# At each hand-over between sub-layers GpSimd sums four squares instead of eight and then waits, VectorE sums the other four in PSUM, and TensorE's total moves behind two more low parts

## The chip, the core and the metric

One NeuronCore of a Trainium2 chip runs the whole program. The metric is device time in microseconds (us) for one execution, median of three runs. TensorE multiplies matrices into PSUM; VectorE, ScalarE and GpSimd work element by element; SyncE issues the DMA transfers. Each engine takes its own instructions in order, and engines wait for each other on semaphores.

## The reference, cut to what matters

Two layers, each a chain of three sub-layers: a feed-forward network, a mixer (window attention beside a gated recurrence), a second feed-forward network. Each sub-layer starts with an RMS norm of x over 1024 features, and 512 tokens run through all of it in float32:

```python
def rms_norm(x, gain):
    xf = x.astype(jnp.float32)
    y = xf * lax.rsqrt(jnp.mean(xf * xf, axis=-1, keepdims=True) + NORM_EPS)
    return (y * gain.astype(jnp.float32)).astype(x.dtype)

for layer in range(DEPTH):
    g = norm_gains[layer]
    h = rms_norm(x, g[0])
    x = x + 0.5 * rms_norm(swiglu(h, w_ffn_in[layer, 0], w_ffn_out[layer, 0]), g[1])
    h = rms_norm(x, g[2])
    proj = h @ w_in[layer]
    ...
    x = x + rms_norm(y, g[3])
    h = rms_norm(x, g[4])
    x = x + 0.5 * rms_norm(swiglu(h, w_ffn_in[layer, 1], w_ffn_out[layer, 1]), g[5])
```

## The kernel before

**Layout.** Features lie on the 128 partitions: x is eight tiles `X[:, k, :]` (k = 0 to 7) of 128 by 512. Every float32 product is made of three matmuls with operands split into a high and a low part: high weight by high x, high weight by low x, low weight by high x (lines 760 to 762). Weights come as a stream of chunks of 128 by 1024 into the four slots of `RAW`. ScalarE copies a chunk's high part into `WHI` (`split_hi`, line 474), GpSimd subtracts it to get the low part in `WLO` (`split_lo`, line 395), and SyncE then loads the next chunk into that slot.

**The hand-over.** Between two sub-layers there is a hand-over (`pre` on each engine); there are six in all, counted here from 1. Hand-overs 2 and 5 lead into a mixer, the other four into a feed-forward network. The norm's factor `R` is applied after the first projection, so the matmuls can start on x times gain before the mean is known. ScalarE makes the high parts `HHI` (line 494) and the eight squares; VectorE makes the eight low parts `HLO` (line 1169). TensorE runs the first four chunks in `four`: the matmuls on the high parts (lines 781, 782), then four matmuls for each low part (line 789), with one total in their midst (line 810). The total multiplies `SS`, the sum of the eight squares, by a matrix of ones into bank 4. ScalarE makes `R` of it in two steps (lines 483, 485), and VectorE takes the four finished banks times `R` (line 1091). Then the next chunks can use the banks.

**The sum of squares before.** Two slots of `SQ` hold squares. GpSimd adds them up into `SS` (lines 415 and 419), and the third square waits in ScalarE for the first add, and so on. GpSimd splits chunk 3 between its first and second add, and goes on with chunk 4 after its last.

**Chunks 4, 5 and 6.** After a hand-over into a feed-forward network, ScalarE's queue holds: high part of chunk 4, the two steps of `R`, a table load (line 610), high part of chunk 5, SiLU of the first gate (line 622), the high part `UHI` of the product (line 627), the same for the second pair, and then the high part of chunk 6. VectorE in turn takes gate and up (`TMP`, `UB`), multiplies them in place (line 1208), makes the low part `ULO` (line 1212), and takes the second pair. GpSimd's low part of each chunk follows ScalarE's high part.

**Only in hand-over 1.** VectorE copies a small bias table out of PSUM behind low part 3 (`setup_bias`, line 1123). SyncE waits for it, sends it to memory (`rel_scratch`, line 347), waits until it has landed, and loads it back as `bias` (line 355); ScalarE waits for that before its first `UHI`. Behind the last low part VectorE runs eleven tiny operations (`setup_bounds`, lines 1128 to 1145) ahead of its first take.

In the quoted functions below, `act`, `pool`, `dve`, `pe` and `sp` are ScalarE, GpSimd, VectorE, TensorE and SyncE.

Of the kernel before, what the change touches and what calls it, by code (L numbers as in the profile page):

```python
# [89 lines left out]
HALF = SEQ // 2  # L90
HALVES_OF = [slice(0, HALF), slice(HALF, SEQ)]
SPLIT_TILES = 4
TOTAL_AFTER = 4

INPUT_PARTS = [(k, w) for w in HALVES_OF for k in range(SPLIT_TILES)] + \
    [(k, slice(0, SEQ)) for k in range(SPLIT_TILES, KT)]
# [1 line left out]
XT = len(INPUT_PARTS)  # L98
BATCHES = [[0], [1, 2], [3], [4], [5, 6], [7], [8, 9], [10], [11]]
TEMPS = [(5, 0), (5, 1), (7, 1), (5, 0), (5, 1), (6, 1), (5, 0), (4, 0), 6, 5, 4, 6]  # L100
LAST = 3 * DEPTH - 1


# [26 lines left out]
LAYER_SQ = 52  # L130
# [37 lines left out]
def build_program(nc, xT, stream, params, sinks, rel_bias, one_hot, masks, out):  # L168
    with ExitStack() as ctx:
        def sb(name, shape, dt=F32, scope=ctx):  # L170
            return scope.enter_context(nc.sbuf_tensor(name, shape, dt))
# [47 lines left out]
        YSQ = sb("YSQ", [P, SEQ])  # L219
        RP = sb("RP", [P, SEQ])  # L220
        ZHI = sb("ZHI", [P, KT, SEQ], F32R)
        Slog = S[:, 0:8 * WINDOW].rearrange("p (n k) -> p n k", n=8)
        Ssink = S[:, 8 * WINDOW:]
        SIGF, SIGNF, SIGQ, FG = (GATE[:, n, :] for n in range(4))
# [2 lines left out]

        pair = [ctx.enter_context(nc.psum_tensor(f"pair{n}", [P, 2 * SEQ], F32)) for n in range(2)]
        bank += [half[:, SEQ * n:SEQ * n + SEQ] for half in pair for n in range(2)]

        rel_scratch = nc.dram_tensor("rel_scratch", (CHUNK * HEADS * RELS,), F32, kind="Internal").ap()
        rel_rows = SM[0:HEADS, :, :].rearrange("p a b -> p (a b)")[:, 0:RELS]
# [136 lines left out]
        @block.gpsimd  # L369
        def _(pool):  # L370
            pool.memset(eps[:], NORM_EPS)
            pool.memset(ones[:], 1.0).then_inc(ones_ready, 1)
            pool.memset(block_ones[:], 0.0)
            pool.memset(ident[:], 0.0)
            pool.drain()
            for h in range(2):
                pool.memset(block_ones[64 * h:64 * h + 64, 64 * h:64 * h + 64], 1.0)
                pool.drain()
            pool.affine_select(out=ident[:], in_=ident[:], compare_op=ALU.not_equal, fill=1.0, base=0,
                               pattern=[[-1, P]], channel_multiplier=1)  # L380
            pool.drain()

            pool.memset(small[:, 2, 0:1], 0.0).then_inc(w_split, RAW_SLOTS)
            pool.memset(small[:, 2, 1:2], 0.0).then_inc(w_used, SPLIT_SLOTS)
            pool.memset(small[:, 2, 2:3], 0.0).then_inc(proj_free, PROJ_BANKS)
            pool.memset(small[:, 2, 3:4], 0.0).then_inc(sq_free, SQ_SLOTS)
            pool.memset(small[:, 2, 5:6], 0.0).then_inc(yh_r, 1)
            pool.memset(small[:, 2, 4:5], 0.0).then_inc(const_ready, 1)

            def split_lo(L, c, i=0, per=0, cols=CW):  # L390

                n = c % RAW_SLOTS

                pool.wait_ge(w_hi, L * LAYER_CHUNKS + i * per + (c + 1))
                pool.tensor_tensor(WLO[:, n, 0:cols], RAW[:, n, 0:cols], WHI[:, n, 0:cols], ALU.subtract)\  # L395
                    .then_inc(w_split, 1)

            def pre(L, s, c0):

                if L == 0 and s == 0:  # L400
                    for n in range(2):
                        pool.wait_ge(w_hi_first, n + 1)
                        pool.tensor_tensor(WLO[:, n, half_chunk[0]], RAW[:, n, half_chunk[0]], WHI[:, n, half_chunk[0]],
                                           ALU.subtract).then_inc(w_split_first, 1)
                        pool.wait_ge(w_hi, n + 1)
                        pool.tensor_tensor(WLO[:, n, half_chunk[1]], RAW[:, n, half_chunk[1]], WHI[:, n, half_chunk[1]],
                                           ALU.subtract).then_inc(w_split, 1)
                for n in range(2, 4) if L == 0 and s == 0 else range(3):
                    split_lo(L, c0 + n)
                for k in range(1, KT):  # L410
                    if k > 1:
                        pool.drain()
                    pool.wait_ge(sq_done, L * LAYER_SQ + (Q_PRE[s] + k + 1))
                    if k == 1:
                        pool.tensor_tensor(SS[:], SQ[:, 0, :], SQ[:, 1, :], ALU.add).then_inc(sq_free, 2)
                        if L > 0 or s > 0:
                            split_lo(L, c0 + 3)
                    else:
                        pool.tensor_tensor(SS[:], SS[:], SQ[:, k % 2, :], ALU.add).then_inc(sq_free, 1)

            def split_rest(L, c0, c1):

                with pool.Fori(0, (c1 - c0) // RAW_SLOTS) as i:
                    for n in range(RAW_SLOTS):
                        split_lo(L, c0 + n, i, RAW_SLOTS)

            for L in range(DEPTH):
                pre(L, 0, C_UP0)
                split_rest(L, C_UP0 + 4, C_KV)
                pre(L, 1, C_KV)  # L430
                for c in range(C_GROUP0, C_GROUPS + 3):
                    split_lo(L, c, cols=CW // 2 if c < C_GROUPS else CW)
                for t in range(NT):
                    it = L * NT + t

                    def ya_square():

                        pool.wait_ge(sq_done, L * LAYER_SQ + (Q_YA + t + 1))
                        pool.tensor_tensor(RP[:], RP[:], SQ[:, 0, :], ALU.add).then_inc(sq_free, 1)

                    pool.wait_ge(logit_ready, it + 1)
                    split_lo(L, C_GROUPS + 4 * t + 3)
                    pool.wait_ge(staged, it * STAGES + 3)
                    split_lo(L, C_GROUPS + 4 * t + 4)
                    if t == NT - 1:
                        ya_square()
                    pool.wait_ge(staged, it * STAGES + 6)
                    split_lo(L, C_GROUPS + 4 * t + 5)
                    if t < NT - 1:
                        pool.wait_ge(staged, it * STAGES + 7)  # L450
                        ya_square()
                        pool.wait_ge(staged, (it + 1) * STAGES + 1)
                    split_lo(L, C_GROUPS + 4 * t + 6)
                for c in range(C_OUT + 3, C_UP1):
                    split_lo(L, c)
                pre(L, 2, C_UP1)
                split_rest(L, C_UP1 + 4, LAYER_CHUNKS)
            for n, k in enumerate(POOL_TILES):
                pool.wait_ge(last_scaled, n + 1)
                pool.tensor_tensor(X[:, k, HALVES_OF[1]], X[:, k, HALVES_OF[1]], Y[:, k, HALVES_OF[1]], ALU.add)\  # L460
                    .then_inc(pool_out, 1)
# [3 lines left out]
        def _(act):  # L465
# [31 lines left out]
            def pre(L, s, c0, cols=CW):  # L497

                g = L * 3 + s
                sq = lambda k: square(L, Q_PRE[s] + k, X[:, k, :])  # L500
                if g == 0:
                    act.wait_ge(w_dma_first, 16)
                    act.activation(WHI[:, 0, half_chunk[0]], RAW[:, 0, half_chunk[0]], ACT.Copy).then_inc(w_hi_first, 1)
# [578 lines left out]
        def _(dve):  # L1082
# [64 lines left out]
            def pre(L, s):  # L1147

                g = L * 3 + s
                parts = parts_of(g)  # L1150
                for batch in BATCHES if g > 0 else []:
                    if batch[0] in (0, SPLIT_TILES):
                        dve.wait_ge(post_r, 2 * (g - 1) + batch[0] // SPLIT_TILES + 1)
                    for p in batch:
                        scaled(g - 1, p, temp(p), *parts[p])
                    dve.drain()
                    for p in batch:
                        k, w = parts[p]
                        dve.tensor_tensor(X[:, k, w], X[:, k, w], temp(p), ALU.add).then_inc(x_ready, 1)  # L1159
                    if batch[-1] == SPLIT_TILES - 1 and s == 2:  # L1160
                        dve.wait_ge(sq_done, L * LAYER_SQ + (Q_POST[1] + KT - 1))
                        dve.tensor_copy(Y[:, KT - 2, HALVES_OF[1]], bank[3][:, 0:HALF]).then_inc(proj_free, 1)
                    if batch[-1] == 2 * SPLIT_TILES - 2:
                        take_last()
                gain = par[:, L, P_GAIN + 2 * s * KT:]
                for k in range(KT):
                    p = max(p for p, part in enumerate(parts) if part[0] == k)
                    dve.wait_ge(h_hi, hi_part(g, p))
                    dve.scalar_tensor_tensor(out=HLO[:, k, :], in0=X[:, k, :], scalar=gain[:, k:k + 1],  # L1169
                                             in1=HHI[:, k, :], op0=ALU.mult, op1=ALU.subtract).then_inc(h_lo, 1)  # L1170
                    if g == 0 and k == 3:
                        setup_bias()
                if g == 0:
                    setup_bounds()
                dve.wait_ge(pre_r, g + 1)
# [328 lines left out]
```

## Time and profile before

| | |
|---|---|
| time, median of 3 runs | 1951.98 us (1951.89 to 1952.05) |
| span of the profiled execution | 1950.2 us, first to last instruction |
| TensorE matmul (PE) busy | 1921.5 us, 99% of the span |
| VectorE (DVE) busy | 694.2 us, 36% |
| ScalarE (ACT) busy | 694.0 us, 36% |
| GpSimd (POOL) busy | 870.7 us, 45% |

The span lies 1.8 us under the median; durations are read from the profiled execution, and differences are put on the median. Ends of matmuls are modelled, so that TensorE's starts are the safer numbers, and its busy share says little about how near it is to its peak.

### The profile page before, as it was taken

The numbers are of one execution on the slowest core, as the hardware profiler recorded it, in microseconds if no ns is written. First come the engines' busy times: TensorE is split into PE (matmuls) and PEld (weight loads), VectorE is DVE, ScalarE is ACT, GpSimd is POOL, SyncE is SP. The second block draws the span as 40 slices with busy tenths as digits, with TensorE's granted clock in tenths as the row PEclk, the third lists the DMA queues.
The fourth block names the chain that finished last, engine by engine and source line by source line (L and its number), as shares of the span: only waits on it lengthen the run. The fifth ranks groups of instructions, "written<-read, shape, count | busy, mean of one in ns | idle before, by whom it ended". The sixth has DMA issues, their size and how long they took to land.

```text
span 1950.2 us, 29511 instructions
## 1 busy us (share of the span) xinstructions
PE 1921.5 (99%) x11306; PEld 1580.6 (81%) x11306; DVE 694.2 (36%) x1103; ACT 694.0 (36%) x1035; POOL 870.7 (45%) x409
## 2 busy tenths in 40 slices
PE   8999999999999999999999999999999999999997
PEld 6888888877778888888888888888777788888887
DVE  5222210376666322210162222105666672222103
ACT  5323232454545323232353232224554453222221
POOL 6444454453235443444454444455422354434452
PEclk9999999999999999999999999999999999999999
DMA  5332323231212222233222323232321123222231
GB/s 180 106 107 86 107 97 110 95 99 55 67 65 74 101 97 96 97 107 109 88 97 87 107 86 105 100 99 86 108 66 56 61 81 108 97 97 97 98 110 63
DMA packets 54329, 182.82 MB, mean 94 GB/s; under 512 B 6728, under 2 KB 10344, under 8 KB 54248
## 3 DMA queue, kind: packets, MB, share of 16 engines
q1 hardware_dynamic: 54248, 181.65, 27.6%
q8 instruction: 62, 1.02, 0.2%
q14 instruction: 19, 0.16, 0.0%
HBM read 179.14 MB, written 2.49 MB: 93 GB/s over the span
## 4 chain that ended last, share of the span: by engine, by line
PE 92%; DVE 5%; DVEq 1%; ACT 1%; POOLq 0%; issue 0%; DMA 0%; SPq 0%; POOL 0%; ACTq 0%
PE bank L760 26%; PE bank L762 26%; PE bank L761 26%; PE pair L931 2%; DVE HLO L1169 2%; PE bank L789 2%; PE bank L781 2%; PE bank L782 2%; PE pair L760 1%; PE pair L762 1%; PE pair L761 1%; DVE SM L1327 1%; PE pair L810 1%; DVE X L1159 1%; DVE pair L1107 0%
## 5 line engine op out<-in xcount | busy, mean ns | idle before, releaser
L395 POOL TENSOR_TENSOR WLO<-RAW,WHI 128x1024 fp32r<-128x1024 f32 (+1 forms) x334 | 790.4, 2386 | 1016.7 <-ACT WHI L474 847.5
L761 PE MATMUL bank<-HLO,WHI 128*128 128x512 f32 (+1 forms) x1632 | 632.2, 387 | 0.0
L760 PE MATMUL bank<-HHI,WHI 128*128 128x512 f32 x1568 | 620.5, 396 | 1.2 <-DVE TMP L1091 1.0
L762 PE MATMUL bank<-HHI,WLO 128*128 128x512 f32 x1568 | 610.7, 390 | 0.0
L474 ACT ACTIVATE WHI<-RAW 128x1024 fp32r<-128x1024 f32 (+1 forms) x334 | 335.5, 1038 | 82.2 <-PE bank L762 61.6
L761 PEld LDWEIGHTS bank<-HLO,WHI 128*128 128x128 f32 x1632 | 306.6, 188 | 60.4 <-issue 0.5
L760 PEld LDWEIGHTS bank<-HHI,WHI 128*128 128x128 f32 x1568 | 294.2, 188 | 67.2 <-issue 3.2
L762 PEld LDWEIGHTS bank<-HHI,WLO 128*128 128x128 f32 x1568 | 294.3, 188 | 61.9
L760 PE MATMUL bank<-UHI,WHI 128*128 128x512 f32 x616 | 242.7, 394 | 0.0
L762 PE MATMUL bank<-UHI,WLO 128*128 128x512 f32 x616 | 241.5, 392 | 0.0
L761 PE MATMUL bank<-ULO,WHI 128*128 128x512 f32 x616 | 239.0, 388 | 0.0
L627 ACT ACTIVATE UHI<-UB 128x512 f32 (+1 forms) x88 | 55.6, 632 | 467.8 <-DVE UB L1208 467.8
L1091 DVE TENSOR_TENSOR UB<-bank,R 128x512 f32<-128x512 f32 x88 | 60.8, 691 | 372.3 <-PE bank L762 372.3
L1092 DVE COPY Y<-bank 128x512 f32<-128x512 f32 x40 | 27.6, 690 | 386.1 <-PE bank L762 363.6
L762 PEld LDWEIGHTS bank<-UHI,WLO 128*128 128x128 f32 x616 | 115.6, 188 | 27.1
L761 PEld LDWEIGHTS bank<-ULO,WHI 128*128 128x128 f32 x616 | 115.6, 188 | 25.9
L760 PEld LDWEIGHTS bank<-UHI,WHI 128*128 128x128 f32 x616 | 115.8, 188 | 23.0
L559 ACT ACTIVATE SQ<-Y 128x512 f32<-128x512 f32 x40 | 25.3, 632 | 281.2 <-DVE Y L1092 281.2
L1091 DVE TENSOR_TENSOR TMP<-bank,R 128x512 f32<-128x512 f32 x88 | 60.9, 692 | 179.0 <-PE bank L762 168.9
L622 ACT ACTIVATE TMP<-TMP 128x512 f32<-128x512 f32 x88 | 55.6, 631 | 151.9 <-DVE TMP L1091 151.8
L1212 DVE TENSOR_TENSOR ULO<-UB,UHI 128x512 f32 (+1 forms) x88 | 60.9, 692 | 80.2 <-ACT UHI L627 80.2
L781 PE MATMUL bank<-HHI,WHI 128*128 128x256 f32 (+1 forms) x272 | 84.2, 334 | 3.5 <-ACT HHI L494 3.4
(203 smaller groups left out, 1832.5 us busy)
## 6 DMA issues: line engine op xcount, KB each, us to landing
RAW<-stream SPq DMA_DIRECT2D x335, 512.0 KB, 3.7
yT<-X SPq DMA_DIRECT2D x16, 128.0 KB, 1.8
X<-xT SPq DMA_DIRECT2D x3, 512.0 KB, 8.7
RAW<-stream SPq DMA_DIRECT2D x2, 256.0 KB, 3.3
X<-xT SPq DMA_DIRECT2D x2, 256.0 KB, 4.5
bias<-rel_scratch SPq DMA_DIRECT2D x4, 128.0 KB
rel_scratch<-SM SPq DMA_DIRECT2D x1, 382.0 KB
mask_sb<-masks SPq DMA_DIRECT2D x1, 256.0 KB, 8.8
```

The costliest lines, as they stand in the source:

```text
L395: pool.tensor_tensor(WLO[:, n, 0:cols], RAW[:, n, 0:cols], WHI[:, n, 0:cols], ALU.subtract)\
L474: act.activation(WHI[:, n, 0:cols], RAW[:, n, 0:cols], ACT.Copy).then_inc(w_hi, 1)
L622: act.activation(TMP[:], TMP[:], ACT.Silu).then_inc(silu_ready, 1)
L627: act.activation(u, UB[:], ACT.Copy).then_inc(u_hi, 1)
L760: pe.matmul(dst, WHI[:, slot, lhs], rhs_hi, start=first, stop=False)
L761: pe.matmul(dst, WHI[:, slot, lhs], rhs_lo, start=False, stop=False)
L762: ins = pe.matmul(dst, WLO[:, slot, lhs], rhs_hi, start=False, stop=last)
L781: pe.matmul(bank[j][:, w], WHI[:, slot, lhs], hi[:, k, w], start=start, stop=False)
L782: pe.matmul(bank[j][:, w], WLO[:, slot, lhs], hi[:, k, w], start=False, stop=False)
L789: ins = pe.matmul(bank[j][:], WHI[:, slot, lhs], HLO[:, k, :], start=False, stop=k == KT - 1)
L1091: return dve.tensor_tensor(dst, src, R[:], ALU.mult)
L1212: dve.tensor_tensor(lo, UB[:], hi, ALU.subtract).then_inc(u_lo, 1)
```

## The change

GpSimd does all four chunk splits first, then adds only squares 0 to 3 (three adds, each from a buffer of its own: two `SQ` slots, `TMP`, `UB`), and then waits for all eight low parts before it goes on with chunk 4. Square 4 goes straight into PSUM bank 4. VectorE adds it to GpSimd's sum there after low part 2, adds squares 5, 6 and 7 after low parts 4, 5 and 6, and writes the last sum back to `SS`. TensorE's total moves from behind low part 4 to behind low part 6.

```diff
-TOTAL_AFTER = 4
+TOTAL_AFTER = 6
+POOL_SUMS = 4
...
+SUM_BANK = 4
+SUM_AFTER = {2: 4, 4: 5, 5: 6, 6: 7}
...
+        PRE_SQ = [SQ[:, 0, :], SQ[:, 1, :], TMP[:], UB[:], None, SQ[:, 0, :], SQ[:, 1, :], TMP[:]]
...
+        PRE_SQ[POOL_SUMS] = bank[SUM_BANK]
...
-                for n in range(2, 4) if L == 0 and s == 0 else range(3):
+                for n in range(2, 4) if L == 0 and s == 0 else range(4):
                     split_lo(L, c0 + n)
-                for k in range(1, KT):
+                for k in range(1, POOL_SUMS):
                     if k > 1:
                         pool.drain()
                     pool.wait_ge(sq_done, L * LAYER_SQ + (Q_PRE[s] + k + 1))
                     if k == 1:
-                        pool.tensor_tensor(SS[:], SQ[:, 0, :], SQ[:, 1, :], ALU.add).then_inc(sq_free, 2)
-                        if L > 0 or s > 0:
-                            split_lo(L, c0 + 3)
+                        pool.tensor_tensor(SS[:], PRE_SQ[0], PRE_SQ[1], ALU.add).then_inc(sq_free, 2)
                     else:
-                        pool.tensor_tensor(SS[:], SS[:], SQ[:, k % 2, :], ALU.add).then_inc(sq_free, 1)
+                        pool.tensor_tensor(SS[:], SS[:], PRE_SQ[k], ALU.add).then_inc(sq_free, 1)
+
+                pool.wait_ge(h_lo, (L * 3 + s) * KT + KT)
...
-                sq = lambda k: square(L, Q_PRE[s] + k, X[:, k, :])
+
+                def sq(k):
+
+                    if k < 2:
+                        act.wait_ge(sq_free, L * LAYER_SQ + (Q_PRE[s] + k + 1))
+                    elif k > POOL_SUMS:
+                        act.wait_ge(sq_free, L * LAYER_SQ + (Q_PRE[s] + SQ_SLOTS + (2 if k < KT - 1 else 3)))
+                    elif g == 0 and k == POOL_SUMS:
+                        act.wait_ge(setup_pe, 1)
+                    act.activation(PRE_SQ[k], X[:, k, :], ACT.Square).then_inc(sq_done, 1)
+
...
+                def sum_square(k):
+
+                    dve.drain()
+                    if k == POOL_SUMS:
+                        dve.wait_ge(sq_free, L * LAYER_SQ + (Q_PRE[s] + SQ_SLOTS + POOL_SUMS))
+                    dve.wait_ge(sq_done, L * LAYER_SQ + (Q_PRE[s] + k + 1))
+                    in0, in1 = (SS[:], bank[SUM_BANK]) if k == POOL_SUMS else (bank[SUM_BANK], PRE_SQ[k])
+                    dve.tensor_tensor(SS[:] if k == KT - 1 else bank[SUM_BANK], in0, in1, ALU.add).then_inc(sq_free, 1)
+
                 for k in range(KT):
...
+                    if k in SUM_AFTER:
+                        sum_square(SUM_AFTER[k])
```

VectorE's queue at hand-over 1, before (`HLO` is a low part, `pair1` holds the small bias table, `lbw` and `lb_all` belong to `setup_bounds`):

```order
L1169 SCALAR_TENSOR_TENSOR HLO<-X,par,HHI 128x512 [waits h_hi] x3
L1123 COPY SM<-pair1 8x191 [waits setup_pe]
L1169 SCALAR_TENSOR_TENSOR HLO<-X,par,HHI 128x512 [waits h_hi] x4
L1128 TENSOR_TENSOR lbw<-lbw 128x4 [waits setup_act]
L1130 RECIPROCAL lbw<-lbw 128x4
```

VectorE's queue at the same place, now (`pair0` is the pair of banks whose first half is bank 4):

```order
L1194 SCALAR_TENSOR_TENSOR HLO<-X,par,HHI 128x512 [waits h_hi] x2
L1189 TENSOR_TENSOR pair0<-SS,pair0 128x512 [waits sq_done,sq_free]
L1194 SCALAR_TENSOR_TENSOR HLO<-X,par,HHI 128x512 [waits h_hi]
L1138 COPY SM<-pair1 8x191 [waits setup_pe]
L1194 SCALAR_TENSOR_TENSOR HLO<-X,par,HHI 128x512 [waits h_hi]
L1189 TENSOR_TENSOR pair0<-pair0,SQ 128x512 [waits sq_done]
L1194 SCALAR_TENSOR_TENSOR HLO<-X,par,HHI 128x512 [waits h_hi]
L1189 TENSOR_TENSOR pair0<-pair0,SQ 128x512 [waits sq_done]
L1194 SCALAR_TENSOR_TENSOR HLO<-X,par,HHI 128x512 [waits h_hi]
L1189 TENSOR_TENSOR SS<-pair0,TMP 128x512 [waits sq_done]
L1194 SCALAR_TENSOR_TENSOR HLO<-X,par,HHI 128x512 [waits h_hi]
L1143 TENSOR_TENSOR lbw<-lbw 128x4 [waits setup_act]
```

Four adds came in between the low parts; low part 3, the copy of the bias table and all that follows now stand behind an add that waits for GpSimd and for square 4.

TensorE's queue at hand-over 1, before (low parts, the total, low parts):

```order
L789 MATMUL bank<-HLO,WHI 128x512 x20
L810 MATMUL pair<-SS,ones 128x512
L789 MATMUL bank<-HLO,WHI 128x512 x12
L889 UNCONDITIONAL_BRANCH
L889 ISA
```

TensorE's queue at the same place, now:

```order
L804 MATMUL bank<-HLO,WHI 128x512 x28
L825 MATMUL pair<-SS,ones 128x512
L804 MATMUL bank<-HLO,WHI 128x512 x4
L904 UNCONDITIONAL_BRANCH
L904 ISA
```

The total moved behind eight more matmuls, at all six hand-overs.

## Rows read from the trace of the kernel before

**Rows 1.** Page, the chain that ended last: shares of the span by engine.

```profile
PE 92%; DVE 5%; DVEq 1%; ACT 1%; POOLq 0%; issue 0%; DMA 0%; SPq 0%; POOL 0%; ACTq 0%
```

**Rows 2.** TensorE in order of time, hand-over 3: start, us, line, operation, [idle<-releaser].

```profile
624.62 4.70 PE L789 MATMUL bank<-HLO,WHI 128*128 128x512 f32 x20
629.15 1.02 PE L810 MATMUL pair<-SS,ones 128*128 128x512 f32 x2
...
632.21 2.11 PE L789 MATMUL bank<-HLO,WHI 128*128 128x512 f32 x8 [1.10 <-DVE HLO L1169]
634.56 0.49 PE L760 MATMUL bank<-HHI,WHI 128*128 128x512 f32 x1 [0.24 <-DVE TMP L1091]
...
645.58 0.39 PE L760 MATMUL bank<-HHI,WHI 128*128 128x512 f32 x1
```

**Rows 3.** VectorE in order of time, hand-over 3.

```profile
619.77 13.04 DVE L1169 SCALAR_TENSOR_TENSOR HLO<-X,par,HHI 128x512 fp32r<-128x512 f32 x8
633.74 0.69 DVE L1091 TENSOR_TENSOR TMP<-bank,R 128x512 f32<-128x512 f32 x1 [0.92 <-PE bank L789]
```

**Rows 4.** GpSimd in order of time, hand-over 3.

```profile
642.25 4.75 POOL L395 TENSOR_TENSOR WLO<-RAW,WHI 128x1024 fp32r<-128x1024 f32 x2 [5.81 <-ACT WHI L474]
```

**Rows 5.** The low parts' line, all 48: ns min/median/max, first and last start.

```profile
L1169 DVE SCALAR_TENSOR_TENSOR HLO<-X,par,HHI x48: 737/1774/2857, 6.6 to 1596.6; 128x512 fp32r<-128x512 f32 x48
```

**Rows 6.** ScalarE in order of time, hand-over 3.

```profile
630.97 0.63 ACT L485 ACTIVATE R<-R 128x512 f32<-128x512 f32 x1
...
637.03 0.63 ACT L627 ACTIVATE UHI<-UB 128x512 fp32r<-128x512 f32 x1 [1.93 <-DVE UB L1208]
```

**Rows 7.** TensorE in order of time, hand-overs 2 and 5.

```profile
393.36 4.70 PE L789 MATMUL bank<-HLO,WHI 128*128 128x512 f32 x20
...
402.02 0.50 PE L760 MATMUL bank<-HHI,WHI 128*128 128x512 f32 x1
...
1358.03 4.70 PE L789 MATMUL bank<-HLO,WHI 128*128 128x512 f32 x20
...
1366.53 0.50 PE L760 MATMUL bank<-HHI,WHI 128*128 128x512 f32 x1
```

**Rows 8.** VectorE in order of time, hand-over 2.

```profile
400.68 0.11 DVE L1220 MEMSET kT<- 128x64 f32 x1 [0.45 <-ACT R L485]
...
401.28 0.69 DVE L1091 TENSOR_TENSOR kT<-bank,R 128x512 f32<-128x512 f32 x1 [0.41 <-PE bank L789]
```

**Rows 9.** TensorE in order of time, hand-over 1.

```profile
24.20 4.69 PE L789 MATMUL bank<-HLO,WHI 128*128 128x512 f32 x20
30.86 1.73 PE L810 MATMUL pair<-SS,ones 128*128 128x512 f32 x2 [1.97 <-POOL SS L419]
...
36.63 0.49 PE L760 MATMUL bank<-HHI,WHI 128*128 128x512 f32 x1 [0.25 <-DVE TMP L1091]
```

**Rows 10.** Two windows: us, busy by engine (PE, PEld, DVE, ACT, POOL), granted clock, DMA share, GB/s.

```profile
5.00:10.00 5.00, 3.42 (x16) 2.44 (x15) 2.16 (x5) 2.22 (x4) 1.71 (x2) 1.00 0.89 312
...
31.30:34.60 3.30, 3.30 (x8) 2.05 (x7) 0.00 (x0) 1.88 (x3) 1.81 (x1) 0.50 0.50 120
```

**Rows 11.** GpSimd, then VectorE (`setup_bounds`), in order of time, hand-over 1.

```profile
19.89 1.37 POOL L415 TENSOR_TENSOR SS<-SQ 128x512 f32<-128x512 f32 x1 [0.99 <-ACT SQ L479]
...
26.45 0.15 DVE L1136 TENSOR_TENSOR lbw<-lbw 128x4 f32<-128x4 f32 x1
26.68 1.30 DVE L1138 TENSOR_TENSOR lb_all<-lbw 128x4 f32<-128x4 f32 x1
```

**Rows 12.** SyncE's queue in order of time, hand-over 1.

```profile
20.58 0.46 SPq L347 DMA_DIRECT2D rel_scratch<-SM  x1
31.03 2.57 SPq L355 DMA_DIRECT2D bias<-rel_scratch  x4
```

**Rows 13.** DMA packets by size, from 22 to 24 us, then from 36 to 38 us.

```profile
DMA packets 208, 0.71 MB, mean 354 GB/s; under 512 B 38, under 2 KB 38, under 8 KB 207
...
DMA packets 88, 0.30 MB, mean 150 GB/s; under 512 B 15, under 2 KB 15, under 8 KB 88
```

## The prediction

> **What bounds the kernel now.** I read the chain that ended last first: 92% of it is TensorE and 5% VectorE [rows 1]. TensorE hardly ever pauses, so that an edit elsewhere moves the time only where TensorE stands still because of it. Then I read the six hand-overs in order of time, since only they change, and looked for the gap ahead of each TensorE row and the name in its bracket.
>
> Into a feed-forward network (hand-over 3 here; 4 and 6 read alike) TensorE meets two gaps: 1.10 us before the last eight low-part matmuls, waiting for a low part, and 0.24 us before the next chunk, waiting for VectorE's first take [rows 2]. The first gap is VectorE against GpSimd: a low part alone takes 0.74 us, the median is 1.77 [rows 5], and eight took 13.04 [rows 3]. The clearest case is in hand-over 1, where a tiny add of two SBUF tiles took 0.15 us and the next of its kind, beside GpSimd's adds, 1.30 [rows 11]. The last eight low-part matmuls begin at 632.21, after `R` is complete at 631.60 [rows 2, 6]. So `R` has time to spare there, for the take at least.
>
> In hand-overs 2 and 5 TensorE does not wait for low parts. In hand-over 1 it waits 1.97 us for GpSimd's sum, and then runs 3.3 us at a granted clock of 0.50, the lower of its two levels [rows 9, 10].
>
> **The low parts: a small gain.** With GpSimd's adds ended before low part 1, VectorE needs some 8 x 0.74 + 4 x 0.69 = 8.7 us for low parts and adds (an add that reads or writes PSUM does not stand in the trace; I take 0.69, the take's, which also reads one PSUM operand; half or double that would leave the result) [rows 3, 5]. From 619.77, with half a microsecond for GpSimd's last early add, that is done at 629.0. TensorE would reach the total at 630.96 (below): no wait for a sum or a low part is left in hand-overs 2 to 6. The bound of the gain is the 1.10.
>
> **The later total: a cost.** Twenty low-part matmuls take 629.15 - 624.62 = 4.53 us, 0.2265 each [rows 2]. Twenty-eight take 6.34. So the total starts at 624.62 + 6.34 = 630.96 rather than 629.15. From its start to the end of `R` it took 631.60 - 629.15 = 2.45 [rows 2, 6], so `R` comes at 633.41. The four matmuls behind the total end long before. Now `R` is late, and TensorE waits for it and the take: 0.07 from `R`, 0.69, and 0.13 to the first matmul [rows 2, 3]. That is 634.30 against 634.56 before: 0.26 gained of the 1.10.
>
> **What is late next: chunk 6.** Chunks 5 and 6 are split behind `R`: table load, chunk 5 in ScalarE and GpSimd, SiLU, the product, which GpSimd's split of chunk 5 holds up, two high parts, chunk 6. GpSimd's two splits from 642.25 take 4.75; the first, chunk 6, ends at 644.63, which is `R` + 13.03 [rows 4, 6]. It held for the four hand-overs of this kind. TensorE began chunk 6 at 645.58, 11.02 after its restart [rows 2], so 0.95 was to spare. After the change `R` + 13.03 is 646.44, and TensorE starts at about 646.54 (0.1 for the semaphore), though ready at 634.30 + 11.02 = 645.32. Net +0.96 in each of three hand-overs: **+2.9**. Chunk 7 follows 2.4 later and is due 5.5 after chunk 6, so it ends there.
>
> **Hand-overs 2 and 5.** No 1.10 was lost there, and the total moves back all the same. `R` is at 393.36 + 6.34 + 2.45 = 402.15. VectorE then clears two small pieces (0.11 each) and takes: 0.2 + 0.69, and 0.1 to TensorE, at 403.1 against 402.02: +1.1 [rows 7, 8]. Hand-over 5: 1358.03 + 6.34 + 2.45 + 1.0 = 1367.8 against 1366.53: +1.3 [rows 7]. Together **+2.4**. The chunks behind are not held by `R` alone, and I price nothing further.
>
> **Hand-over 1.** The new order puts an add that waits for GpSimd ahead of low part 3. GpSimd's adds begin at 19.89, and three of about 1.4 end at 24.1 [rows 11]. Then VectorE: the add (24.8), four low parts, the small copy and three adds, to 30.2; the last low part 30.9. TensorE gets to the total at 24.20 + 6.34 = 30.54 [rows 9], so the 1.97 wait goes, and `R` is at 33.0. But behind low part 7 stand the eleven operations of `setup_bounds`. They lay under the wait before. GpSimd's split of chunk 4 (2.4 us, from [rows 4]), which now waits for low part 7 too, starts with them and holds the third of them until 33.3; the rest at about 0.15 each ends near 34.3 [rows 11]. Take and restart: 35.1 against 36.63, 1.5 gained. TensorE has then stood still for 2.5 us, more than the 1.97 after which the clock was 0.50 for 3.3 us [rows 9, 10]. I let it fall again: half of 3.3 is 1.65, and chunk 6 starts 1.65 + 11.02 after the restart, at 47.8, against 36.63 + 11.02 = 47.65. **+0.1**; with the clock up, chunk 6 is due at 46.1 by TensorE and by `R` alike, **-1.5**.
>
> The Trainium skill (TensorE: Matmul & The Clock Gate, Why this matters for your kernels) puts the idle gap that costs the clock higher than any gap here. By that rule the clock stays up and the sum is 1.6 lower. The trace disagrees: 0.50 after 1.97 us, so I keep the fall as the likelier.
>
> SyncE also waits for the copy of the bias table, now near 26. Before, it waited 10.45 us for that transfer [rows 12], partly behind weight chunks, as the window from 22 to 24 us holds none of its packets (191 floats each) yet [rows 13]. Then come four issues, 2.57, and all had landed 2.4 after (no packet of their 128 floats from 36 us on [rows 12, 13]). That gives 38 without the queue and 41.4 with all of the 10.45. `UHI` needs it at `R` + 5.43 = 38.4 [rows 6]. So it costs between nothing and 3.0 of chunk 6's supply, at most 1.4 past the 47.8. I take nothing, since the queue ahead is gone.
>
> **Sum.** 2.9 + 2.4 + 0.1 = +5.4 on a span of 1950.2, and the 1.8 between span and median stays: **1957.4 us**, 0.27% slower.
>
> **Rivals.**
> - *The clock stays up in hand-over 1*, the skill's rule above: +2.9 + 2.4 - 1.5 = +3.8, **1955.8**. For it: the gap is only somewhat longer than 1.97. Against: that one row. Chance 0.17.
> - *Chunk 6 is not late*, the side on which it isn't slower: if ScalarE or GpSimd handled chunk 5 less than 0.95 + 0.2 later, or the product escaped the hold, the three hand-overs gain 0.26 each: -0.8 + 2.4 + 0.1 = +1.7, **1953.7**. It decides at a supply 1.1 us shorter. Against: the same 13.03 four times. Chance 0.14.
> - *That, and hand-over 1 goes smoothly* (clock up, `setup_bounds` not held, restart at 33.9): -0.8 + 2.4 - 2.7 = -1.1, **1950.9**. Chance 0.06.
> - *The clock falls in hand-overs 2 and 5 too*, where the gap grows to about 1.4: two times up to 1.65 more, **1960.7**. Against: from 5 to 10 us TensorE was idle for 1.58 us in all and the clock stayed at 1.00 [rows 10]. Or the bias is late: +1.4. Chance 0.13.
> - The forecast has the rest, 0.50.
>
> **How the numbers follow.** A measurement of this kernel tells 0.2%, 3.9 us, from no change: 1948.1 to 1955.9. The forecast's own range is 1956.2 to 1958.6, by the parts that I rounded. From 1953.2 to 1960.3 about 8 in 10 are held: the forecast, the first rival, most of the second and half of the fourth. Slower: 0.48 of the forecast, half of the first rival, all of the fourth, 0.69; faster by over 3.9 us needs more than all gaps that go, 0.03; the rest, 0.28, is no change.
>
> **What would show it.** VectorE's low parts near 0.74 us in hand-overs 2 to 6, with no TensorE row waiting for `HLO`. TensorE's gap after the last low part about 1.4 us, released by the take, in hand-overs 2 to 6. A gap of about 1.1 us at chunk 6, released by `WLO`, in hand-overs 3, 4 and 6. In hand-over 1 no wait for `SS`, a gap near 2.5 us behind `setup_bounds`, and a clock of 0.50 after it. I am wrong if chunk 6's split ends less than 12 us after `R`, or if `R` comes less than 2.4 us after the total.

## The result, and the profile after

The changed kernel takes 1958.57 us (median of five runs, 1958.44 to 1959.14) against 1951.98 before (five runs beside it): 1.0036 times as long, 95% interval 1.0025 to 1.0047, slower by 6.6 us. Forecast were 1957.4 and a range from 1953.2 to 1960.3. The profiled execution spans 1956.7 us against 1950.2.

The page's rows for the engines say little: TensorE's busy time is that of before, VectorE and GpSimd do less (694.2 and 870.7 us before).

```profile
PE 1920.8 (98%) x11306; PEld 1581.3 (81%) x11306; DVE 676.3 (35%) x1127; ACT 691.3 (35%) x1035; POOL 834.4 (43%) x385
...
PE 88%; DVE 4%; issue 3%; POOL 2%; DVEq 1%; ACT 1%; DMA 0%; SPq 0%; POOLq 0%; ACTq 0%
```

TensorE's share of the chain that ended last fell from 92% to 88% [rows 1]. Where it stands still is read in order of time. Hand-over 3, TensorE (start, us, line, operation, [idle<-releaser]):

```profile
626.72 6.51 PE L804 MATMUL bank<-HLO,WHI 128*128 128x512 f32 x28
633.06 1.02 PE L825 MATMUL pair<-SS,ones 128*128 128x512 f32 x2
...
636.37 0.49 PE L775 MATMUL bank<-HHI,WHI 128*128 128x512 f32 x1 [1.35 <-DVE TMP L1106]
...
648.61 0.50 PE L775 MATMUL bank<-HHI,WHI 128*128 128x512 f32 x1 [1.05 <-POOL WLO L400]
648.94 0.40 PE L776 MATMUL bank<-HLO,WHI 128*128 128x512 f32 x1
649.18 0.39 PE L777 MATMUL bank<-HHI,WLO 128*128 128x512 f32 x1
```

Beside [rows 2]: no wait for a low part is left. A gap of 1.35 us ahead of the restart, released by the take, stands in place of 1.10 and 0.24, and one of 1.05 us, released by GpSimd's split, ahead of chunk 6, where there was none. In hand-over 2, where TensorE restarted at 402.02 without a gap [rows 7], there is now one too:

```profile
403.28 0.50 PE L775 MATMUL bank<-HHI,WHI 128*128 128x512 f32 x1 [1.36 <-DVE kT L1106]
```

The other engines at hand-over 3: VectorE's low parts, all 48 and two of hand-over 3 with an add between them; `R`; GpSimd's split of chunk 6.

```profile
L1194 DVE SCALAR_TENSOR_TENSOR HLO<-X,par,HHI x48: 728/743/1300, 6.4 to 1598.1; 128x512 fp32r<-128x512 f32 x48
```

```profile
627.37 0.74 DVE L1194 SCALAR_TENSOR_TENSOR HLO<-X,par,HHI 128x512 fp32r<-128x512 f32 x1
628.21 0.70 DVE L1189 TENSOR_TENSOR pair<-pair,SQ 128x512 f32<-128x512 f32 x1
628.82 0.74 DVE L1194 SCALAR_TENSOR_TENSOR HLO<-X,par,HHI 128x512 fp32r<-128x512 f32 x1
```

```profile
634.88 0.63 ACT L490 ACTIVATE R<-R 128x512 f32<-128x512 f32 x1
```

```profile
646.17 2.38 POOL L400 TENSOR_TENSOR WLO<-RAW,WHI 128x1024 fp32r<-128x1024 f32 x1 [5.81 <-ACT WHI L479]
```

The median low part fell from 1774 ns to 743 [rows 5]. An add with one operand in PSUM takes 0.70. `R` is complete at 635.51, which is 2.45 after the total, and the split ends at 648.55, `R` + 13.04.

**Where the 6.5 us lie.** For each hand-over I take the time from the first low-part matmul to the restart (2 and 5) or to chunk 6's first matmul (the others), after minus before; for the mixer of layer 0 that from the restart of hand-over 2 to the first low part of hand-over 3. The starts of chunk 6 of before that [rows 2] doesn't hold are 47.62, 1012.29 and 1610.09.

| stretch | forecast | measured |
|---|---|---|
| hand-over 1: 23.58 against 23.42 | +0.1 | +0.16 |
| hand-over 2: 9.66 against 8.66 | +1.1 | +1.00 |
| mixer of layer 0: 223.44 against 222.60 | 0 | +0.84 |
| hand-over 3: 21.89 against 20.96 | +0.96 | +0.93 |
| hand-over 4: 21.87 against 20.95 | +0.96 | +0.92 |
| hand-over 5: 9.66 against 8.50 | +1.3 | +1.16 |
| hand-over 6: 21.89 against 20.95 | +0.96 | +0.94 |
| all else | 0 | +0.55 |

Of the last line 0.1 to 0.2 lies behind each of the four new gaps ahead of chunk 6, up to the next hand-over or the end; part of that is the first matmul after the gap, which takes 0.33 us to the next where the second takes 0.24 (648.61, 648.94, 649.18 above). Each kernel's stretches are read from one profiled execution, and in that of the kernel before the clock fell in hand-over 1 [rows 10]; more on that below. Two lines want a closer look: hand-over 1, which came out near the forecast by another way, and the mixer, which the change does not touch.

**Hand-over 1** of the changed kernel: TensorE, then GpSimd's split of chunk 4, VectorE (`setup_bounds` and its first take), ScalarE and SyncE's queue, and then a window behind the restart (us, busy by engine PE, PEld, DVE, ACT, POOL, granted clock, DMA share, GB/s).

```profile
24.16 6.51 PE L804 MATMUL bank<-HLO,WHI 128*128 128x512 f32 x28
30.50 1.02 PE L825 MATMUL pair<-SS,ones 128*128 128x512 f32 x2
...
35.12 0.49 PE L775 MATMUL bank<-HHI,WHI 128*128 128x512 f32 x1 [2.67 <-DVE TMP L1106]
...
47.74 0.50 PE L775 MATMUL bank<-HHI,WHI 128*128 128x512 f32 x1 [1.44 <-POOL WLO L400]
```

```profile
30.89 2.37 POOL L400 TENSOR_TENSOR WLO<-RAW,WHI 128x1024 fp32r<-128x1024 f32 x1 [6.87 <-DVE HLO L1194]
```

```profile
31.05 2.24 DVE L1147 TENSOR_TENSOR lbw<-lbw 128x4 f32<-128x4 f32 x1
...
34.30 0.68 DVE L1106 TENSOR_TENSOR TMP<-bank,R 128x512 f32<-128x512 f32 x1
```

```profile
40.09 0.63 ACT L642 ACTIVATE UHI<-UB 128x512 fp32r<-128x512 f32 x1 [4.25 <-DMA bias<-rel_scratch]
```

```profile
25.69 0.35 SPq L352 DMA_DIRECT2D rel_scratch<-SM  x1
35.00 2.57 SPq L360 DMA_DIRECT2D bias<-rel_scratch  x4
```

```profile
35.10:38.50 3.40, 3.38 (x15) 2.80 (x16) 2.95 (x2) 0.74 (x2) 2.41 (x1) 1.00 0.46 117
```

The total at 30.50, the tiny operation held for 2.24 us by GpSimd's split, and the restart at 35.12 are as forecast. Behind the gap of 2.67 us the clock stayed at 1.00, though, the upper level (2.4 GHz); and the first `UHI` waited for the bias table until 40.09, `R` + 7.14 (`R` at 32.95) instead of `R` + 5.43. SyncE waited 9.3 us for the transfer (25.69 to 35.00) and not just the part of 10.45 that I had put down to the queue.

**The mixer of layer 0.** VectorE at two places 74 us apart, both at predicated copies, then TensorE at both places:

```profile
430.02 2.72 DVE L1354 COPY_PREDICATED SM<-mask_sb,pair 128x512 f32<-128x512 uint32 x2 [0.50 <-issue]
...
502.54 1.34 DVE L1354 COPY_PREDICATED SM<-mask_sb,pair 128x512 f32<-128x512 uint32 x1
504.32 1.31 DVE L1354 COPY_PREDICATED SM<-mask_sb,pair 128x512 f32<-128x512 uint32 x1 [0.44 <-issue]
```

```profile
432.80 0.69 PE L946 MATMUL pair<-QE,KE 64*64 64x64 f32 x32 [0.95 <-DVE SM L1354]
...
505.68 0.69 PE L946 MATMUL pair<-QE,KE 64*64 64x64 f32 x32 [0.90 <-DVE SM L1354]
```

VectorE stands for 0.50 and 0.44 us where it waits for nothing that the profile shows ("issue"), and TensorE, which needs those copies, for 0.95 and 0.90; before, its gaps there were 0.53 and 0.54. From 429.6 to 431.4 us, and again from 504.0 to 505.8, the only packet of all DMA queues is one of 8 KB in the instruction queue:

```profile
q14 instruction: 1, 0.01, 1.4%
...
q14 instruction: 1, 0.01, 1.5%
```

The packet starts some 0.7 us behind the end of the stop, so that it stands beside it and is not shown to be what VectorE waits for. Before, that queue moves nothing from 428 to 432 or from 500 to 506 us. Counting all of VectorE's records (drains included) from its first, numbered 0, the two held copies are 398 and 526, 128 apart, and the change has put 18 records ahead of each.

### The profile page after: what moved, and what is told of

The parts are those of the page before. It is cut to its first block, busy times and chain, and to the rows that moved or that the text cites. A ratio compares the mean times of both kernels' runs of the same rounds, so it can differ in the third digit from the quotient of the medians.

```text
span 1956.7 us, 29519 instructions
## 1 busy us (share of the span) xinstructions
PE 1920.8 (98%) x11306; PEld 1581.3 (81%) x11306; DVE 676.3 (35%) x1127; ACT 691.3 (35%) x1035; POOL 834.4 (43%) x385
## 4 chain that ended last, share of the span: by engine, by line
PE 88%; DVE 4%; issue 3%; POOL 2%; DVEq 1%; ACT 1%; DMA 0%; SPq 0%; POOLq 0%; ACTq 0%
PE bank L775 26%; PE bank L777 25%; PE bank L776 25%; PE pair L946 2%; POOL WLO L400 1%; PE bank L796 1%; PE bank L797 1%; PE bank L804 1%; PE pair L775 1%; PE pair L777 1%; PE pair L776 1%; DVE SM L1354 1%; DVE X L1174 1%; DVEq L1184 1%; DVE pair L1122 1%
## 5 line engine op out<-in xcount | busy, mean ns | idle before, releaser
L1239 DVE TENSOR_TENSOR ULO<-UB,UHI 128x512 f32 (+1 forms) x88 | 65.8, 747 | 81.9 <-ACT UHI L642 81.9
```

The costliest lines, as they stand in the source:

```text
L1239: dve.tensor_tensor(lo, UB[:], hi, ALU.subtract).then_inc(u_lo, 1)
```

## The experiments

My theory at this point: the later total costs, the shorter low parts give part of it back; chunk 6's supply behind `R` makes the rest; in hand-over 1 the bias table decides; and the mixer's stops come from where instructions stand in VectorE's stream. Rivals: the low parts or the adds themselves cost time; GpSimd's new wait does; the mixer's stops come from something that the hand-over leaves late. Each experiment is compared with the kernel before on the same chip, which took 1951.60, 1951.64 or 1951.84 us there. The changed kernel itself was timed only once, beside 1951.98, so that a difference against its 1958.57 can be off by up to 0.4 us for the chip.

**The total back behind low part 4** in the changed kernel:

```diff
-TOTAL_AFTER = 6
+TOTAL_AFTER = 4
```

> The changed kernel with the total back behind low part 4; adds, waits and buffers as changed. Theory (the later total is the cost): R comes back to its old place after the first low part, so hand-overs 2 and 5 return to before (about -1.1 each against the changed kernel). In hand-overs 3, 4 and 6 the low parts no longer hold TensorE and chunk 6 follows R by 13.1 us, 1.8 us earlier than now: about 0.85 faster than before at each. Hand-over 1 stays at about +0.1 by its bias table. Sum against before: -2.5 us, near 1949.5. Rival (the adds on VectorE or GpSimd's wait are the cost): the time stays within 2 us of the changed kernel's 1958.6. Sign in the trace: SS complete before TensorE reaches the total in hand-overs 2 to 6.

Measured 1950.91 us, 0.9996 of before (0.9987 to 1.0005): the later total is what makes the changed kernel slow, by 7.7 us, and the adds, the early sums and the wait together leave the time where it was. In the traces hand-overs 2 and 5 take 1.23 us less than in the changed kernel, and 3, 4 and 6 1.79 less, which makes 7.8. Hand-over 3 of this kernel, TensorE:

```profile
625.03 4.70 PE L804 MATMUL bank<-HLO,WHI 128*128 128x512 f32 x20
629.57 1.02 PE L825 MATMUL pair<-SS,ones 128*128 128x512 f32 x2
630.02 3.33 PE L804 MATMUL bank<-HLO,WHI 128*128 128x512 f32 x12
633.61 0.49 PE L775 MATMUL bank<-HHI,WHI 128*128 128x512 f32 x1 [0.26 <-DVE TMP L1106]
...
645.13 0.50 PE L775 MATMUL bank<-HHI,WHI 128*128 128x512 f32 x1 [0.34 <-POOL WLO L400]
```

From the first low part to chunk 6 it takes 20.10 us (20.96 before): the 1.10 is gained, and a gap of 0.34 ahead of chunk 6, whose split ends at `R` + 13.06, takes part of it back. Of the miss against the expected time 0.8 is the mixer's: its gaps are 0.91 and 0.89 here too.

**The total behind low part 6 in the kernel before**, nothing else:

```diff
-TOTAL_AFTER = 4
+TOTAL_AFTER = 6
```

> The kernel before with one number changed: the total behind low part 6; GpSimd still adds all eight squares. Theory: R is late by the same eight matmuls, and in hand-overs 3, 4 and 6 by the 1.1 us wait for low part 6 on top, since that wait now stands ahead of the total: chunk 6 about 3.1 us later at each; hand-overs 2 and 5 about 1.1 later each; hand-over 1 loses its wait for the sum (the clock may stay up) and gains about 1. Sum +10 us, near 1962, slower than the changed kernel. Rival (the later total costs nothing, the adds do): within 2 us of 1952.

Measured 1966.81 us, 1.0078 (1.0065 to 1.0092). Hand-over 3, TensorE:

```profile
632.05 1.20 PE L789 MATMUL bank<-HLO,WHI 128*128 128x512 f32 x4 [1.58 <-DVE HLO L1169]
633.09 1.02 PE L810 MATMUL pair<-SS,ones 128*128 128x512 f32 x2
```

The total now stands behind low part 6, which VectorE, slowed by GpSimd's adds, delivers at 632.05; before, that wait lay under the making of `R`. From the first low part to chunk 6 it is 24.15 us, 3.2 more than before, where the changed kernel has 21.89. The late total needs the quick low parts, and without them it costs 15 us instead of 7.7. Of the 5 us above the expected 1962, 1.5 lies in hand-over 4, where the clock fell in this execution, and 1.1 in hand-over 5, where TensorE waits 0.50 for a low part; the rest I can't place. In the mixer the gaps are 0.52 and 0.54, as before.

**Chunk 5 ahead of `R`** in the changed kernel (hand-overs into a feed-forward network):

```diff
                 split_hi(L, c0 + 4, cols=cols)
+                if s != 1:
+                    split_hi(L, c0 + 5)
                 act.wait_ge(pre_sum, g + 1)
...
-                        elif b == 0:
-                            split_hi(L, c0 + 5)
```

> The changed kernel with ScalarE's high part of chunk 5 moved ahead of its wait for the total, in the four hand-overs into a feed-forward network. Theory (chunk 6 waits because it stands R plus 13 us behind a queue that holds chunk 5): ScalarE's 1.06 us and GpSimd's hold on the product leave the path, chunk 6's split ends about 10.4 us after R, and TensorE no longer waits at chunk 6 in hand-overs 3, 4 and 6: -1.05 each, about -3.2 against the changed kernel, near 1955.4; hand-over 1 stays, as it waits for the bias table. Rival (chunk 6 is late for its DMA or for GpSimd's wait): no change, 1958.6.

Measured 1957.11 us, 1.0029 (1.0018 to 1.0039). The step is right: chunk 6 is split at `R` + 10.3, the gap ahead of it is gone in hand-overs 3, 4 and 6, which take 1.23, 0.95 and 1.23 less. Hand-over 1 took 1.7 back: GpSimd splits chunks 4 and 5 back to back over `setup_bounds`, and two of its tiny operations are held:

```profile
30.34 2.23 DVE L1147 TENSOR_TENSOR lbw<-lbw 128x4 f32<-128x4 f32 x1
...
32.72 2.15 DVE L1150 TENSOR_TENSOR lb_all<-lbw 128x4 f32<-128x4 f32 x1
```

TensorE stands for 4.64 us there, and then the clock is 0.50. With that the time missed the expected 1955.4.

**The copy of the bias table ahead of VectorE's first add**, in the changed kernel:

```diff
                 for k in range(KT):
...
+                    if g == 0 and k == 2:
+                        setup_bias()
                     if k in SUM_AFTER:
                         sum_square(SUM_AFTER[k])
-                    if g == 0 and k == 3:
-                        setup_bias()
```

> The changed kernel with VectorE's copy of the small bias table moved ahead of its first add of a square, so that SyncE sends it at about 20.5 us as before and not at 25.7. Theory (hand-over 1 lost its gain because the first UHI waited for the bias table, at 40.09 instead of R plus 5.43 = 38.4): UHI is not held, chunk 6 is there at about 46.1, and TensorE begins it at 46.2 instead of 47.7: -1.5 us against the changed kernel, near 1957.1. Rival (the bias table is off the path, VectorE's setup operations set the restart and with it chunk 6): no change.

Measured 1957.53 us, 1.0029 (1.0018 to 1.004). `UHI` is at `R` + 5.40 again (37.77), and chunk 6's split at `R` + 13.03, so that the table was what held it. The transfer, issued at 18.76, still took 11.4 us until SyncE went on at 30.20. In the profiled execution the clock fell behind the gap of 2.43, and chunk 6 came at 46.94, by TensorE's own pace, so that this execution shows only 0.2 of the expected 1.5 in hand-over 1.

**The same, with `setup_bounds` out of hand-over 1**, at the end of the first network's loop:

```diff
-                if g == 0:
-                    setup_bounds()
                 dve.wait_ge(pre_r, g + 1)
...
                     body(i, False)
+                if L == 0 and s == 0:
+                    setup_bounds()
                 down(L, s, c1, j1, DOWN_CHUNKS)
```

> The changed kernel, with the copy of the bias table ahead of the first VectorE add and setup_bounds moved out of hand-over 1, to the end of the first feed-forward network's loop; the total stays behind low part 6. My theory: then hand-over 1 reads like 3, 4 and 6: total near 30.4, R near 32.9, a gap of about 1.35 us ahead of a restart at 33.8 (35.12 in the changed kernel), chunk 6 at R + 13.1, 46.0, behind a gap of about 1.05, instead of 47.74; all else as in the changed kernel. 1956.7 us. If the clock falls in hand-over 1, its 1.65 us take up the gap at chunk 6 and some 0.6 more: 1957.3. Rival: chunk 6 of hand-over 1 is late for another reason than the bias table, and stays near 47.7: 1958.4.

Measured 1957.01 us, 1.0027 (1.0017 to 1.0038). TensorE, hand-over 1:

```profile
29.94 1.02 PE L825 MATMUL pair<-SS,ones 128*128 128x512 f32 x2
...
33.25 0.49 PE L775 MATMUL bank<-HHI,WHI 128*128 128x512 f32 x1 [1.36 <-DVE TMP L1106]
...
45.47 0.50 PE L775 MATMUL bank<-HHI,WHI 128*128 128x512 f32 x1 [1.06 <-POOL WLO L400]
```

It reads like hand-over 3, as expected, from the first low part (23.59) to chunk 6 in 21.88 us instead of 23.58. So the bias table and `setup_bounds` together made all that was particular about hand-over 1.

**Without GpSimd's wait for the low parts**, in the changed kernel:

```diff
-                pool.wait_ge(h_lo, (L * 3 + s) * KT + KT)
```

> The changed kernel, but GpSimd goes on with chunk 4 without waiting for the eight low parts. My theory: this wait neither costs nor brings anything in this kernel. In hand-over 3 the high part of chunk 4 is ready at 629.85, so the split would run from there to 632.3 and hold low part 7, which TensorE needs only behind the total, at about 634; chunk 4 is not what TensorE waits for. In hand-over 1 the split would run from 27.3 to 29.7 under low parts 5 and 6, the total would come about 1.2 us later, setup_bounds would run free of it, and the restart would be near 34.9 instead of 35.12, with chunk 6 still held by the bias table. 1958.5 us, between 1957.5 and 1959.5. Rival: the wait is what gives VectorE its short low parts in time. Then low parts 5 to 7 of about 2 us in every hand-over, the total later by half a microsecond or more in each, 1961.5 or more.

Measured 1958.36 us, 1.0034 (1.0022 to 1.0046): the wait is free, and it buys nothing. In hand-overs 3, 4 and 6 the last low part alone is held (2.65 us); in hand-over 3 it ends at 632.45, ahead of TensorE's total at 632.64, and it is needed only behind that. In hand-over 1 the split of chunk 4 now runs from 27.16 to 29.79, and VectorE shows what it holds:

```profile
27.63 0.70 DVE L1187 TENSOR_TENSOR pair<-pair,SQ 128x512 f32<-128x512 f32 x1
28.23 2.10 DVE L1192 SCALAR_TENSOR_TENSOR HLO<-X,par,HHI 128x512 fp32r<-128x512 f32 x1
```

The add that reads PSUM and one SBUF tile takes its 0.70 under the split; the low part, which reads two SBUF tiles, waits for the split's end. The Trainium skill (SBUF — State Buffer, Who interferes with whom) says that VectorE shares its second pair of SBUF ports with GpSimd under an exclusive lock; the trace agrees, with these two rows.

**18 more instructions at VectorE's start, in the kernel before** (9 pairs; in the changed kernel below 2 pairs):

```diff
             dve.drain()
+            for n in range(9):
+                dve.memset(small[:, 2, 6:7], 0.0)
+                dve.drain()
             for L in range(DEPTH):
```

> The kernel before with 18 more instructions on VectorE at its start (nine tiny clears of one unused number for each partition, each with a drain), where VectorE waits anyway. In the changed kernel VectorE stands still for 0.50 us ahead of its instruction 398 (the predicated copy of the first mixer) and 0.44 us ahead of its instruction 526, 128 later, each time beside an 8192-byte instruction transfer, and TensorE's gaps there are 0.95 and 0.90 instead of 0.53 and 0.54. The change has put 18 more VectorE instructions ahead of that place. Theory: it is the place of the instruction in VectorE's stream that makes these stops, nothing that the hand-over does. So this kernel, whose hand-overs are those of before, shows the same two stops at the same two copies, gaps of about 0.95 and 0.90 near 431 and 504, and takes about 0.8 us more: 1952.4 where before takes 1951.6. Rival: the late work of the new hand-overs makes them (a buffer or a DMA that comes later). Then the gaps stay at 0.53 and 0.54 and the time is that of before.

VectorE and TensorE in the padded kernel of before, whose hand-overs are untouched:

```profile
427.69 2.71 DVE L1327 COPY_PREDICATED SM<-mask_sb,pair 128x512 f32<-128x512 uint32 x2 [0.48 <-issue]
...
501.98 1.30 DVE L1327 COPY_PREDICATED SM<-mask_sb,pair 128x512 f32<-128x512 uint32 x1 [0.45 <-issue]
```

```profile
430.46 0.69 PE L931 MATMUL pair<-QE,KE 64*64 64x64 f32 x32 [0.91 <-DVE SM L1327]
...
503.34 0.69 PE L931 MATMUL pair<-QE,KE 64*64 64x64 f32 x32 [0.90 <-DVE SM L1327]
```

The same two stops, at the same two copies, and TensorE's gaps with them: the place in the stream makes them. The stretch from the restart of hand-over 2 to the first low part of hand-over 3 takes 223.44 us here, as in the changed kernel (222.60 before). The time, 1952.62 us, 1.0004 (0.9995 to 1.0013), is up by about what was expected, but within what can be told apart.

**4 more instructions at VectorE's start, in the changed kernel:**

> The changed kernel with 4 more VectorE instructions at its start (two such clears, each with a drain). Theory: the first stop moves from the predicated copy to the operation four earlier (at 428.56), which waits 1.23 us anyway, and is hidden; TensorE's gap near 432 is 0.55 again. The second moves from the second predicated copy to an operation four earlier that waits for nothing (at 501.70), and stays in the chain: the gap near 505 stays at about 0.9. The time falls by 0.4: 1958.1 if the changed kernel takes 1958.5. Rival, as before: both gaps stay at 0.95 and 0.90.

Measured 1957.67 us, 1.0031 (1.002 to 1.0043). The first gap is 0.52 again, as expected; the second too (0.54), which I had not expected. The operation four earlier waits for nothing, yet VectorE lost no time there. The instruction queue's packet has moved, to 496.89 us, ahead of a wait of 1.63 us of VectorE for TensorE two records before that operation; a stop could lie under that wait, but no row shows it. The rival falls either way, and the stretch between hand-overs 2 and 3 is 222.65.

**All four moves together**: the changed kernel with the total behind low part 4, chunk 5 ahead of `R`, and the two moves of hand-over 1.

> The changed kernel with four edits: the total back behind low part 4; chunk 5's high part ahead of R in hand-overs 1, 3, 4 and 6; the copy of the bias table ahead of the first VectorE add; and setup_bounds out of hand-over 1, to the end of the first feed-forward network's loop. My theory: against the run with the total alone (1950.9) hand-overs 3, 4 and 6 gain about 0.35 each, since chunk 6 no longer comes after its turn; in hand-over 1 R comes near 32.4, the restart near 33.4, chunk 6 at 44.4 instead of 47.35: 1946.9 us. If the clock falls behind the gap of hand-over 1, chunk 6 there starts at 46.0: 1948.5. Rival: the bias table and setup_bounds were not what held hand-over 1; chunk 6 there stays near 47, and the time at 1949.9 or above.

Measured 1945.65 us, 0.9969 (0.9957 to 0.9981): 6.0 us faster than before, some 12.9 faster than the changed kernel. The three moves without the change were not run, so how much of the 6.0 they would bring in the kernel before is open. TensorE, hand-over 1:

```profile
29.40 1.12 PE L825 MATMUL pair<-SS,ones 128*128 128x512 f32 x2 [0.96 <-DVE SS L1189]
...
33.55 0.49 PE L775 MATMUL bank<-HHI,WHI 128*128 128x512 f32 x1 [0.26 <-DVE TMP L1106]
```

Chunk 6 follows at 44.56 without a gap. Against the run with the total alone, hand-overs 3, 4 and 6 gave 0.52 each rather than 0.35, and hand-over 1 gave 2.7 to chunk 6; about another 1 us came in the stretches behind the gaps that went, which I had not counted.

**The same with the 4 instructions more:**

> The fastest kernel so far (total behind low part 4, chunk 5, bias table and setup_bounds moved; 1945.65 in the call before) with the 4 more VectorE instructions at its start. If the two stops of the first mixer are a matter of the place in VectorE's stream, as the two padded kernels showed, the gaps near 427 and 500 fall from 0.90 and 0.88 to about 0.53 each: 1944.9. Otherwise 1945.7.

Measured 1945.66 us, 0.9967 (0.9955 to 0.9979). Both gaps are 0.54, as expected, and the stretch from hand-over 2 to 3 is 0.7 shorter. The expected 1944.9 was not reached, though: the span, 1943.1 against 1943.4, shows less than half of the 0.7, and the median none.

## Why the prediction was right

- **The low parts.** Right: 0.74 us each, the add at 0.70 beside the 0.69 that I took; no wait for a low part or a sum from hand-over 2 on. The run with the total alone shows what it is worth when `R` isn't late: 0.86 in each of hand-overs 3, 4 and 6, after the 0.34 that chunk 6 takes back.
- **The later total.** Right: 30.50 against 30.54 forecast in hand-over 1; `R` 2.45 later than the total; a gap of 1.35 or 1.36 in hand-overs 2 to 6. The 0.07 from `R` to the take stands in none of the rows that the sum names for it; from `R` to the restart it took 0.86 (635.51 to 636.37), where the sum has 0.89.
- **Chunk 6.** Right: the gap of about 1.1 and `R` + 13.04. Moving chunk 5 ahead of `R` removed it, so it was chunk 5 behind the late `R` that made it.
- **Hand-overs 2 and 5.** The mechanism right, the sum 0.24 too high: from `R` to the restart it took 0.86 here too, where the sum has 1.0.
- **Hand-over 1** came out at +0.16 for +0.1 by two errors of equal size, which is luck. "I let it fall again", 1.65: the clock did not fall in the profiled execution. "I take nothing, since the queue ahead is gone": the bias table came as late after its issue as before, but for 1.1 us, and held `UHI` for 1.7. The queue ahead was not the larger part of it: issued at 25 us the table took 9.3 us in all five runs that did so, where the sum's 38 leaves it 7.0. The run without it and `setup_bounds` shows that nothing else was in the way.
- **Missing from the sum:** 0.84 us in the mixer by the change of places in VectorE's stream, and 0.55 elsewhere, mostly behind the new gaps. With these the forecast would have been 1958.8.
- **The rivals.** The clock staying up was the case, but the table filled its place; the fourth rival had named the late table, at +1.4 on top of the fall. "Chunk 6 is not late" did not happen: the gap stands in all of hand-overs 3, 4 and 6.

Open: when the clock falls. In the profiled executions it was 0.50 behind gaps of 1.97 (before, hand-over 1), 1.58, 2.43, 2.70 and 4.64 us, and 1.00 behind 1.95 (before with 18 instructions, hand-over 1 as before) and 2.67 (changed). The rows for 2.43, 1.58 (the total late in the kernel before, hand-over 4), and then 1.58 once more (the same run, hand-over 3):

```profile
35.30:38.60 3.30, 3.30 (x9) 2.54 (x8) 2.60 (x2) 0.63 (x1) 1.90 (x1) 0.50 0.27 84
```

```profile
1002.40:1005.70 3.30, 3.30 (x7) 1.89 (x6) 0.30 (x1) 0.00 (x0) 0.00 (x0) 0.50 0.50 159
...
632.10:635.40 3.30, 2.94 (x10) 1.75 (x10) 0.56 (x1) 1.19 (x2) 0.00 (x0) 1.00 0.46 159
```

The Trainium skill (TensorE: Matmul & The Clock Gate, Why this matters for your kernels) names the gap's length; by that rule only the 4.64 would have cost the clock. The traces disagree, and the gap ahead of the restart alone does not decide: the same 1.58 us, behind the same work, was followed by either level. What else decides was not found, so a forecast of one fall is worth little more than a coin.

This bears on the measured +0.16 of hand-over 1 as well. The kernel before with 18 instructions more runs the same hand-over without the fall (TensorE, then the window of [rows 10]):

```profile
30.74 1.12 PE L810 MATMUL pair<-SS,ones 128*128 128x512 f32 x2 [1.95 <-POOL SS L419]
...
34.89 0.49 PE L760 MATMUL bank<-HHI,WHI 128*128 128x512 f32 x1 [0.26 <-DVE TMP L1091]
...
46.41 0.50 PE L760 MATMUL bank<-HHI,WHI 128*128 128x512 f32 x1 [0.33 <-POOL WLO L395]
```

```profile
31.30:34.60 3.30, 3.30 (x14) 2.23 (x12) 0.54 (x1) 2.61 (x3) 1.73 (x1) 1.00 0.25 56
```

From its first low part (24.10) it takes 10.79 us to the restart and 22.31 to chunk 6, against 12.43 and 23.42 with the fall. So a fall costs 1.64 at the restart, as the prediction had it, but only 1.11 at chunk 6, whose split is not ready before `R` + 13.05 either way; and against a kernel before whose clock stays up, hand-over 1 of the changed kernel is 1.27 longer and not 0.16. The kernel before does both: of its 21 executions beside the first four experiments, the seven with a mean granted clock of 0.997 took 1952.06 to 1952.61 us, the fourteen with 0.998 or 0.999 took 1950.75 to 1951.94. That fits a fall more or less, though the mean holds more than this hand-over.

## What to carry to other kernels

A sum that comes earlier is worth nothing if its consumer is moved later to make room for it: here the early sums alone left the time as it was, for all that they gave 0.86 us in three hand-overs (with three more moves the kernel is 6.0 us faster), and the total's new place took 7.7 us. After moving a producer, follow its result to the last thing that is queued behind it (here two chunk splits behind `R`) and price the slack there. A program with more instructions on an engine can slow code that was not edited; compare gaps in the untouched stretches too.

## What the runs showed of the hardware

- VectorE stops for 0.43 to 0.50 us at two places 128 of its records apart, each with an 8 KB transfer in the instruction queue some 0.7 us later; 18 more instructions ahead of it moved the stops onto TensorE's path (gaps of 0.53 and 0.54 became 0.95 and 0.90 in the kernel with the change, 0.91 and 0.90 in one without).
- The transfer of the bias table (382 KB in one issue) took 9.3 us until SyncE went on in the five runs that issued it at 25 us (9.31 in the changed kernel), and 10.4 to 13.0 in the seven that issued it between 18.6 and 20.6 (10.45 in the kernel before).
- Nearly the same gap in the same work left TensorE's granted clock at either level (1.00 behind 1.95, 0.50 behind 1.97; both behind 1.58); where it fell in hand-over 1, the restart came 1.64 us later.
